# Tile 1's residual between tile 0's pairs in a transformer chain on one core: a reordering of the joints

## The edit

At the joints behind FF1, HGRN, the first SwiGLU and NSA, tile 1's gate product and addition are put between tile 0's pairs (`normed_begin`, `normed_end`, `joint`); behind the last three GpSimd adds the first half of tile 1's row (`tile_added`), and ScalarE squares tile 1 between tile 0's roundings. TensorE transposes tile 1 one contraction block earlier (`k == 1`), and behind NSA it transposes tile 0 inside `accumulate`. The last modulation block of the HGRN stage, two half-blocks, is loaded and multiplied during HGRN's input projection instead of during its output projection. The last HGRN head's scores go to banks 0 and 1, and the output projection begins with tile 1. In the sparse stage's prelude, VectorE copies half of the transposed keys, the compression's hidden product has bank 6, and some weight splits are written later.

```diff
+HIN_ADA = {1: {0: 0, 1: 1, 2: 2}, 2: {0: 3, 1: 4}, 3: {0: 5, 1: 6, 2: 7}, 4: {0: 8, 1: 9}}
...
+        def score_bank(h):
+            return 2 if h < HH - 1 else 0
...
-                    if t and s < 2:
-                        ada_block(A_HIN + t - 1, s)
+                    if s in HIN_ADA.get(t, ()):
+                        n = HIN_ADA[t][s]
+                        ada_block(A_HIN + n // 2, n % 2)
...
             sp.wait_ge(r_c, HH)
-            for half in range(2):
-                ada_block(A_HOUT, half)
...
+            def tile_added(k):
+
+                pool.wait_ge(h_gate, k - 1)
+                gp.tensor_tensor(res[:, 1, 0:512], res[:, 1, 0:512], y[:, 1, 0:512], ALU.add).then_inc(p_add, 1)
...
-            norms(3)
+            norm(3, 0)
+            tile_added(2)
+            norm(3, 1)
...
             def up_starts(q0, k, j):
                 split(1, q0)
                 norm_square(j, 0)
-                norm_high(k, 0)
+                norm_high(k, 0, stop=2)
                 norm_square(j, 1)
+                norm_high(k, 0, start=2)
                 norm_high(k, 1)
...
-            turned_save("kT", nkT.rearrange("p b h t -> p (b h) t"))
+            turned_save("kT", nkT.rearrange("p b h t -> p (b h) t"), 2)
...
+            def normed_begin(k, j):
+
+                affine_pair(k, j, 0, 0)
+                affine_pair(k, j, 0, 1)
+                low(k, 0, 0)
+
+            def normed_end(k, j, begun=1):
+
+                if begun == 1:
+                    low(k, 0, 1)
+                affine_pair(k, j, 0, 2)
+                affine_pair(k, j, 0, 3)
+                low(k, 0, 2)
+                low(k, 0, 3)
...
             residual(1, 0)
             norm_scale(2, 0)
-            normed_tile(2, 2, 0)
-            residual(1, 1)
+            gained(1, 1)
+            normed_begin(2, 2)
+            post_added(1, 1)
+            normed_end(2, 2)
             norm_scale(2, 1)
             normed_tile(2, 2, 1)
...
-            ada(A_HOUT, 0)
-            ada(A_HOUT, 1)
...
-            def up_starts(q0, k, j, m=None):
-                residual(j - 1, 0)
-                if m is not None:
-                    split_one(q0, 0)
-                    norm_scale(j, 0)
-                    gated_half(j - 1, 1, 0)
-                else:
-                    gated_half(j - 1, 1, 0)
-                    norm_scale(j, 0)
-                normed_tile(k, j, 0)
-                if m is not None:
-                    split_one(q0, 1)
-                added(1, 0, 1)
+            def joint(k, j):
+
+                normed_begin(k, j)
                 gated_half(j - 1, 1, 1)
+                low(k, 0, 1)
+                v.wait_ge(p_add, j - 2)
                 added(1, 1, 2).then_inc(p_res, 1)
+                normed_end(k, j, 2)
                 norm_scale(j, 1)
                 normed_tile(k, j, 1)
-            up_starts(Q_F2A, 3, 3, A_HOUT)
+
+            residual(2, 0)
+            split_one(Q_F2A, 0)
+            split_one(Q_F2A, 1)
+            norm_scale(3, 0)
+            gated_first(2)
+            joint(3, 3)
...
             residual(3, 0)
-            for f in range(2):
-                gated_half(3, 1, f)
+            gated_first(3)
+            gated_half(3, 1, 1)
             norm_scale(4, 0)
-            normed_tile(4, 4, 0)
-            added(1).then_inc(p_res, 1)
-            split(2, Q_NQ)
+            v.wait_ge(p_add, 2)
+            added(1, 1, 2).then_inc(p_res, 1)
+            normed_begin(4, 4)
+            normed_end(4, 4)
             norm_scale(4, 1)
             normed_tile(4, 4, 1)
...
             split(0, Q_F2B)
+            residual(4, 0)
             split(1, Q_F2B)
-            up_starts(Q_F2B, 6, 5)
+            norm_scale(5, 0)
+            gated_first(4)
+            joint(6, 5)
...
-                    if turns is not None and k == 2:
+                    if turns is not None and k == 1:
                         norm(turns, 1)
...
-                keep(4, 6)
+                keep(6, 6)
...
+                elif second is not None:
+                    part(0, 1)
+                    second()
+                    part(0, 0)
...
-            project_tiles(Q_HIN, 2, 2, 14)
+            project_tiles(Q_HIN, 2, 2, 8)
...
-                wait(pe, r_am, h)
+                wait(pe, r_am, min(h, HH - 2))
...
-            accumulate(Q_NOUT, 2, late=late_ob, early_high=True)
-            norm(5, 0)
+            accumulate(Q_NOUT, 2, late=late_ob, next_norm=5, early_high=True)
```

More of the change, by code:

```diff
@@ L312, in build @@
         gate_row = sem("gate_row")
+        h_gate, p_add = sem("h_gate"), sem("p_add")
         a_qk, a_qks, a_s, a_m, a_e, a_pt, a_pts, a_o, a_os = [sem("a_" + s) for s in ("qk", "qks", "s", "m", "e", "pt", "pts", "o", "os")]
@@ L324, in build @@
         k_ = {n: sem("k_" + n) for n in ("even", "evens", "wgh", "wgl", "flat", "hid", "hidst", "hidT", "hids", "kc", "kcs", "sq", "rs", "kcd", "kct", "kcts",
-                                         "vb", "vbs", "krope", "kT", "kTs", "g", "gts", "gT", "gs", "gm", "qsq", "ksq", "qT", "qTs", "qr0", "qr1", "qrT", "qrTs",
+                                         "vb", "vbs", "krope", "kT", "kTs", "g", "gts", "gT", "gs", "gm", "qsq", "ksq", "qT", "qTs", "kTd", "qr0", "qr1", "qrT", "qrTs",
                                          "cs", "cm", "ce", "cp", "cT", "cTs", "co", "cos", "tables", "clear", "free", "mask")}
@@ L628, in _ @@
             gp.memset(am[1], 0.0).then_inc(pool_set, 1)
-            pool.wait_ge(ada_used[0], A_HOUT)
-            pool.wait_ge(ada_used[1], A_HOUT)
+            pool.wait_ge(ada_used[0], A_HOUT + 1)
+            pool.wait_ge(ada_used[1], A_HOUT + 1)
             for n in range(2 * HH):
@@ L669, in _ @@
             ins.then_inc(k_["tables"], 1)
+            tile_added(3)
             norms(4)
@@ L719, in _ @@
                 gp.tensor_tensor(o, o, og2[u % 2], ALU.add).then_inc(w_sum, 1)
-            norms(5)
+            norm(5, 0)
+            tile_added(4)
+            norm(5, 1)
             gate_store(3)
@@ L753, in norm_square, with norm_high @@
                 sc.activation(y[:, i, :], res[:, i, :], ACT.Square, accum_out=ss[:, i:i + 1]).then_inc(n_sq, 1)
-            def norm_high(k, i, pairs=1):
-                for q in range(0, 4, pairs):
+            def norm_high(k, i, pairs=1, start=0, stop=4):
+                for q in range(start, stop, pairs):
                     act.wait_ge(n_affine, 8 * (k - 1) + 4 * i + q + pairs)
@@ L891, in _ @@
             post(1, 1)
-            norm_high(2, 0)
+            norm_high(2, 0, stop=2)
+            norm_square(2, 1)
+            norm_high(2, 0, start=2)
+            norm_high(2, 1)
             split(2, Q_HIN)
-            norm_square(2, 1)
-            norm_high(2, 1)
             split(3, Q_HIN)
@@ L982, in _ @@
                 else:
-                    split(3, Q_HOUT)
                     turn_high(1, 0)
                     turn_high(1, 1)
+                    split(3, Q_HOUT)
                 cross_save(h)
@@ L1027, in _ @@
             norm_square(4, 0)
+            norm_square(4, 1)
             norm_high(4, 0)
-            split(2, Q_NQ)
-            norm_square(4, 1)
             act.wait_ge(nsa_in, 16)
@@ L1033, in _ @@
             norm_high(4, 1)
+            split(2, Q_NQ)
             split(3, Q_NQ)
@@ L1058, in _, with turned_save @@
             evac(Q_KVA, 0, kcf[:, 0, :])
-            def turned_save(src, dst, b0=0):
-                for b in range(4):
+            def turned_save(src, dst, n=4):
+                for b in range(n):
                     act.wait_ge(k_[src], b + 1)
@@ L1097, in _ @@
                 r = slice(64 * j, 64 * j + 60)
-                ins = sc.activation(hidt[r, :], psum[r, 4, 0:CHID], ACT.Silu)
+                ins = sc.activation(hidt[r, :], psum[r, 6, 0:CHID], ACT.Silu)
             ins.then_inc(k_["hidst"], 1)
@@ L1251, in gained, with gated_half @@
                 chain(ve.tensor_tensor(y[:, i, :], acc, gain_b[:], ALU.mult))
-            def gated_half(k, i, f, slot=3):
+            def gated_half(k, i, f, slot=3, done=None):
                 v.wait_ge(gain_in, 16 * k + 16)
@@ L1262, in gated_half @@
                 c = slice(512 * f, 512 * f + 512)
-                chain(ve.tensor_tensor(y[:, i, c], psum[:, 2 * i + f, :], gain_b[:, c], ALU.mult))
+                ins = ve.tensor_tensor(y[:, i, c], psum[:, 2 * i + f, :], gain_b[:, c], ALU.mult)
+                if done is None:
+                    chain(ins)
+                else:
+                    ins.then_inc(done, 1)
             def added(i, f0=0, f1=2):
@@ L1268, in added, with post_added, gated_first @@
                 return ve.tensor_tensor(res[:, i, c], res[:, i, c], y[:, i, c], ALU.add)
+            def post_added(k, i):
+                v.wait_ge(p_rstd, 2 * k + i + 1)
+                ve.scalar_tensor_tensor(res[:, i, :], y[:, i, :], stat[:, 38 + i:39 + i], res[:, i, :],
```

(45 more changed lines are left out.)

## The computation

```python
def second_block(x, c, ...):
    c_act = jax.nn.silu(c)
    mods = jnp.einsum('bd,lde->lbe', c_act, ada_w) + ada_b[:, None, :]
    for layer in range(DEPTH_2):
        shift, scale, gate = jnp.split(mods[2 * layer], 3, axis=-1)
        h = modulate(x, norm_mix[layer], shift, scale)      # rms_norm(x, gain) * (1 + scale) + shift
        if layer < N_A_LAYERS:
            y = hgrn2_mixer(h, ...)
        else:
            ...                                              # shared keys and values
            y = nsa_mixer(h, ...)
        x = x + gate[:, None, :] * y
        shift, scale, gate = jnp.split(mods[2 * layer + 1], 3, axis=-1)
        h = modulate(x, norm_ffn[layer], shift, scale)
        x = x + gate[:, None, :] * swiglu(h, ffn_w_in[layer], ffn_w_out[layer])
    return x
```

## The kernel as it stood

| | before |
|---|---|
| median of 3 runs | 1047.74 us (1044.75 to 1048.33) |
| the profiled execution, its own time | 1047.76 us |
| its span in the profile | 1046.0 us |
| TensorE matmul busy | 996.8 us (95%) |
| TensorE weight load busy | 817.7 us (78%) |
| VectorE busy | 741.3 us (71%) |
| ScalarE busy | 513.0 us (49%) |
| GpSimd busy | 127.3 us (12%) |
| TensorE's share of the chain that ended last | 81% |
| VectorE's share of that chain | 10% |
| mean granted TensorE clock | 0.992 |

### Profiler output for the unedited kernel

How to read it: one execution, slowest core, us unless ns; L and a number is a source line. 1 busy time by engine, 2 the same in 40 slices (tenths; PEclk the granted TensorE clock), 3 DMA queues, 4 the chain that set the end, 5 groups by cost and what they waited for, 6 DMA issues and landing times.

```text
span 1046.0 us, 15096 instructions
## 1 busy us (share of the span) xinstructions
PE 996.8 (95%) x5644; PEld 817.7 (78%) x5644; DVE 741.3 (71%) x996; ACT 513.0 (49%) x669; POOL 127.3 (12%) x147
## 2 busy tenths in 40 slices
PE   8998999999988999888999999989999989999998
PEld 6777778888866887776788888768868767888886
DVE  4777777766757779987787786888837776454454
ACT  5745374454445675652444343445367625434341
POOL 1000000000001001760510000013911210000000
PEclk9999999999999999999899999999999999999999
DMA  9993379797744976006698989556340337565541
GB/s 352 360 376 142 121 268 353 274 367 246 278 164 131 395 277 209 2 18 255 184 384 315 333 293 332 210 200 210 103 162 3 101 101 226 173 212 173 201 141 59
DMA packets 113650, 227.65 MB, mean 218 GB/s; under 512 B 5024, under 2 KB 58544, under 8 KB 113600
## 3 DMA queue, kind: packets, MB, share of 16 engines
q1 hardware_dynamic: 112048, 222.34, 59.8%
q0 software_dynamic: 1408, 4.54, 1.6%
q10 hardware_dynamic: 144, 0.10, 0.0%
HBM read 225.90 MB, written 1.06 MB: 217 GB/s over the span
## 4 chain that ended last, share of the span: by engine, by line
PE 81%; DVE 10%; ACT 3%; DMA 2%; issue 2%; SPq 1%; POOL 1%; DVEq 0%; ACTq 0%; PEldq 0%
PE psum L1757 76%; DMA raw<-in_attn_w_qkv 1%; DVE wlo L1162 1%; PE psum L2331 1%; DVE arena L1217 1%; PE psum L1775 1%; DMA adaw<-in_ada_w 1%; PE psum L2186 1%; DVE arena L1263 1%; ACT arena L753 1%; DVE res L1268 1%; PE psum L2059 1%; ACT whi L742 1%; DVE gain_b L1467 1%; DVE arena L1467 1%
## 5 line engine op out<-in xcount | busy, mean ns | idle before, releaser
L1162 DVE TENSOR_TENSOR wlo<-raw,whi 128x2048 fp32r<-128x2048 f32 (+1 forms) x160 | 316.8, 1997 | 145.7 <-ACT whi L742 145.6
L1757 PE MATMUL psum<-whi,xhi 128*128 128x512 f32 x880 | 350.6, 398 | 5.6 <-DVE xlo L1226 3.0
L1757 PE MATMUL psum<-whi,xlo 128*128 128x512 f32 x880 | 345.0, 392 | 0.0
L742 ACT CAST whi<-raw 128x2048 fp32r<-128x2048 f32 (+1 forms) x160 | 267.2, 1676 | 158.7 <-PE psum L1757 119.5
L1757 PE MATMUL psum<-wlo,xhi 128*128 128x512 f32 x880 | 343.7, 392 | 0.0
L1757 PEld LDWEIGHTS psum<-whi,xhi 128*128 128x128 f32 x880 | 166.8, 190 | 43.4 <-issue 7.1
L1757 PEld LDWEIGHTS psum<-whi,xlo 128*128 128x128 f32 x880 | 166.5, 189 | 35.6
L1757 PEld LDWEIGHTS psum<-wlo,xhi 128*128 128x128 f32 x880 | 167.0, 190 | 33.3
L1178 DVE SCALAR_TENSOR_TENSOR adaw<-adaw,crow 128x1024 f32<-128x1024 f32 x112 | 132.2, 1224 | 2.4 <-DMA adaw<-in_ada_w 2.3
L1757 PE MATMUL psum<-whi,hhi 128*128 128x512 f32 x304 | 119.4, 393 | 4.7 <-DVE wlo L1162 2.5
L1757 PE MATMUL psum<-whi,hlo 128*128 128x512 f32 x304 | 118.4, 389 | 0.0
(11 more groups left out here) (265 smaller groups left out, 953.5 us busy)
## 6 DMA issues: line engine op xcount, KB each, us to landing
adaw<-in_ada_w SPq DMA_DIRECT2D x48, 1024.0 KB, 7.4
raw<-in_ffn_w_in SPq DMA_DIRECT2D x88, 512.0 KB
raw<-in_ffn_w_out SPq DMA_DIRECT2D x44, 512.0 KB
raw<-in_w_up SPq DMA_DIRECT2D x16, 1024.0 KB
raw<-in_w_down SPq DMA_DIRECT2D x16, 1024.0 KB
raw<-in_hgrn_w_in SPq DMA_DIRECT2D x16, 1024.0 KB
raw<-in_attn_w_qkv SPq DMA_DIRECT2D x10, 1024.0 KB
adaw<-in_kv_ada_w SPq DMA_DIRECT2D x8, 1024.0 KB, 8.0
```

Source lines behind the costliest of these rows:

```text
L742: sc.copy(whi[:, s, 0:width], raw[:, s, 0:width]).then_inc(hi_ready[s], 1)
L1162: ve.tensor_tensor(wlo[:, s, 0:width], raw[:, s, 0:width], whi[:, s, 0:width].bitcast(F32), ALU.subtract).then_inc(lo_ready[s], 1)
L1757: return te.matmul(dst, lhsT, rhs, start=start, stop=stop, skip_group_check=open_)
```

## Forecast, written ahead of the run

TensorE, busy 95% of the span, was taken to bound the kernel. Gains of 9 + 2 + 2.5 less 1 made 12.5 us, so 1047.7 - 12.5 gave 1035.2 us, range 1028 to 1043 us.

## Measured

New time over old: 0.9831, so faster.

| | before | after |
|---|---|---|
| median | 1047.58 us (4 runs, 1044.75 to 1048.33) | 1028.72 us (4 runs, 1028.01 to 1031.84) |
| ratio to before | | 0.9831, 95% interval 0.9803 to 0.9858 |
| span of the profiled execution | 1046.0 us | 1026.2 us |
| TensorE matmul busy | 996.8 us (95%) | 990.1 us (96%) |
| VectorE busy | 741.3 us | 740.0 us |

The kernel became 18.9 us faster by the medians and 19.8 us by the profiled spans. The work is nearly the same; what went is idle time of TensorE, and 6.7 us of its busy time, almost all in instructions that are as many as before and shorter (the 64 transposes at the four joints took 8.6 us in place of 10.8).

A forecast was written before the change was run, and what follows sets the result against it.

The forecast's parts named there:

- the gain can only come from TensorE's pauses: Whole kernel: TensorE is busy 95% of the span, its feed-forward and projection work untouched, so only pauses at stage joints can shrink.
- About two thirds of some 13 us of long pauses: Four joints, before tile 1's transposes: starting tile 1's chain amid tile 0's pairs returns 9 us of about 13 us.
- The moved modulation block: Joint behind HGRN: four passes of 1.22 us and their transfer leave the residual's front; tile 0's transposes start some 2 us sooner.
- VectorE has room for it: HGRN projection: VectorE has room for the four moved modulation passes of 1.22 us each.
- TensorE runs there without a break: HGRN projection, where the moved modulation passes land: TensorE was said to run without a break; no separate size given.
- The last HGRN head's own banks and the reordered prelude of the sparse stage: Last HGRN head and sparse prelude: together they take some 2.5 us out of waits of 5.2, 1.0 and 1.4 us.
- 1 us was to go back: Sparse query projection and joints: 1 us lost to later weight splits and tile 0's pairs standing behind tile 1's addition.
- The way to a slower kernel: Every joint: VectorE waits for GpSimd's slow or late addition, TensorE stops longer, time ends at 1052 us; slower had chance 0.04.

## Review

### Why the prediction was right, and which terms were too small

The forecast was 1035.2 us in a range of 1028 to 1043 us, 12.5 us less than before; measured were 1028.72 us, 18.9 us less. The direction, the place and the main mechanism were right. The time lies in the range, 0.7 us from its lower edge, and that is in part luck: the step that the gain can only come from TensorE's pauses failed, and no term stood for the low clock behind them. The main cause is the order at the four joints: tile 1's gate product, addition and square now stand amid tile 0's pairs, so tile 1's chain is through when TensorE wants to transpose it. With that order put back and all else of the change kept, the kernel took 1045.42 us, no faster than before (ratio 0.9992). When the transposes' old place went back with it, it took 1039.92 us (ratio 0.9928), so order and place together are worth some 10 to 11 of the 18.9 us with everything else there. With the joints' part of the change alone the kernel took 1034.48 us beside 1048.54 us.

- About two thirds of some 13 us of long pauses in front of tile 1's transposes were to come back, 9 us. This is the term that was too small, and the share of two thirds was given without a reason. The four pauses, 3.49, 3.26, 3.31 and 2.97 us, became 0.21, 0.18, none and 0.18 us: 12.46 us went, nearly all. The chain was taken for only partly hidden, and it is hidden nearly whole. Behind HGRN the way from tile 1's last addition to its transposes hardly changed (494.08 to 497.81 us before, 484.95 to 488.84 us after), but that addition came 7.33 us after tile 0's transposes before and 3.62 us after them now: it moved ahead by 3.71 us, more than the pause of 3.26 us. A part of this was lost again: TensorE now waits 0.87 us in this joint for the rests of tile 0's later pairs, where it waited 0.58 us for a weight's rest before.
- A second price of the pauses was not in the sum at all: the clock behind them. TensorE's busy time fell by 6.7 us, which a sum of pauses cannot hold. Before, the granted clock read 0.57 to 0.79 in eight-us stretches over the joints, and three of the four sets of eight transposes took 1.72 to 1.94 us; after, the clock reads 1.00 and they take 1.03 to 1.09 us. With unread matmuls put into the old pauses and nothing else changed, the kernel took 1043.48 us beside 1046.12 us (ratio 0.9974, 0.9958 to 0.9989), with shorter times at three of the four joints. So some 2.6 us of the gain are the clock's. It is likely more, as in the profiled execution the matmuls kept the clock up at three joints only. Over 19 runs of the kernel before, the time falls as the mean granted clock rises, from 1048.46 and 1050.98 us at 0.990 to 1043.71 us at 0.998. Matmuls of 128x512 start 0.43 us apart right behind a pause and 0.23 us apart two us later, so 0.57 to 0.79 are means of a stretch at both rates. The Trainium skill, on its page "TensorE: Matmul & The Clock Gate", section "What's actually happening", names two levels of this clock, 1.2 and 2.4 GHz; the trace agrees, with 0.43 against 0.23 us.
- The moved modulation block was to let tile 0's transposes behind HGRN start 2 us sooner. With the block put back the kernel took 1031.10 us, 2.4 us more, and TensorE's wait for tile 0 behind HGRN grew from 1.35 to 3.25 us. That VectorE has room for it in HGRN's input projection held, with a small price; that TensorE runs there without a break did not: its wait at the projection's end was 1.31 us before, and in the changed kernel it is 1.73 us with the block there and 1.32 us without.
- The last HGRN head's own banks and the reordered prelude of the sparse stage were to bring 2.5 us. The last head's wait of 2.33 us is gone, and that is most of it; the prelude brought 0.5 to 0.6 us. With the block already back, putting head and prelude back too lengthened the two stretches by 4.79 and 0.53 us in one profiled execution each, the first with low-clock stretches in it; the timed runs do not resolve them (1034.48 and 1031.10 us, ratios to the kernel before 0.9862 and 0.9856).
- 1 us was to go back to later weight splits and to tile 0's pairs. The stretch with the later splits became 4.23 us shorter, and TensorE's waits for weight rests were 2.7 us before and 2.6 us after, so the splits cost nothing that shows. The waits for the rests of tile 0's pairs were 3.0 us before and 3.3 us after. A price that was not named is larger: TensorE's wait for tile 0's scaling grew from 0.63 to 1.30 us behind NSA, where the first step of GpSimd's root took 0.97 us in place of 0.19 us. With VectorE adding the whole row both were the same (1.30 and 0.97 us), so the added work of GpSimd is not the reason; what is stays open.
- The way to a slower kernel was that GpSimd's addition runs slowly or late. It ran 1.28 us against VectorE's 0.69 us, and in the joint behind the first SwiGLU it stood ahead of tile 0's root: TensorE's wait there grew from 0.17 to 0.99 us. With VectorE adding the whole row that wait was 0.18 us again, but TensorE's waits for the rests of tile 0's pairs grew by some 0.5 us at each of the three joints, and the kernel took 1030.94 us, within the scatter of the changed one's runs. The Trainium skill, "GPSIMD Engine Reference", section "4.1 Engine selection", puts two-input elementwise work on GpSimd at about twice VectorE's time, which 1.28 against 0.69 us bears out.

What stays open: how the 18.9 us split exactly. The parts measured one by one (14.1 us for the joints, 2.4 us for the block, the rest for head and prelude) are single steps with intervals of some 2 us to either side and more, timed beside kernels before of 1046.12 and 1048.54 us, and the price of the old order depends on the transposes' place. The new order with the old place of the transposes was not tried, nor the other small parts of the joints one by one (the counts of unread matmuls, and the transposes of tile 0 inside the accumulation behind NSA).

### What to carry to other kernels

Where a matmul engine pauses for the second of two tiles at every joint, look at what the elementwise engines have written in front of that tile's chain, and put its few instructions amid the first tile's work; the rest of the first tile's work can run while the other engines are busy with the second tile's square and root. Here nearly the whole length of such a pause came back, and on top of it what the lower granted clock behind it had cost. Move the consumer's place only together with the producer: with a late tile the earlier transposes made the kernel 5.5 us slower by the medians.

### What the runs showed of the hardware

- A pause's length alone does not tell whether the clock falls. With tile 1's addition and square put back behind tile 0's pairs, the pause behind HGRN was 3.20 us and the one behind NSA 3.21 us; the transposes behind them took 1.09 and 1.97 us, and eight-us stretches over them read 1.00 and 0.57. What decides was not tried.
- The low clock showed behind a shorter wait too. In the kernel before with unread matmuls in the four pauses, tile 0's first matmuls behind NSA followed a wait of 1.45 us and started 0.43 us apart (846.51 to 849.62 us); behind the same 1.45 us in the kernel before without them, they started 0.23 us apart at 1.00.
- Part of the scatter of one kernel's runs goes with the clock. The 19 runs of the kernel before span 1043.71 us at a mean granted clock of 0.998 to 1050.98 us at 0.990, and the ten with tile 1's addition and square put back behind tile 0's pairs 1042.23 us at 0.993 to 1047.45 us at 0.987. That the clock is the reason was not shown.
